# A transformer block on one core: x turned without its norm scale, the scale applied where projections leave PSUM

## The chip, the core and the metric

The kernel runs on 1 NeuronCore of one Trainium2 chip. The metric is device time in microseconds (us) of one execution, as the median of several runs. TensorE (PE) multiplies into PSUM; ScalarE (ACT), VectorE (DVE) and GpSimd (POOL) do the rest; SyncE's queue (SP) issues nearly all loads. The kernel is written by hand engine by engine, and the engines meet at semaphores.

## What is computed

One layer over 256 tokens of width 2048 in float32: a norm, one wide projection `h @ w_in` (14,376 columns), three attention branches, gates, an output projection, and a mixture of 32 experts. Cut to what matters here:

```python
def rmsnorm(x, g):
    y = xf * lax.rsqrt(jnp.mean(xf * xf, axis=-1, keepdims=True) + EPS)
    return (y * g.astype(jnp.float32)).astype(x.dtype)

h = rmsnorm(x, norm1_g)
proj = h @ w_in
(mq, mk, mv, nq, nkv, ng, gq, gk, gv, ga, gg, mg) = jnp.split(proj, offsets, axis=-1)
...   # three attentions o_m, o_n, o_g
gates = jax.nn.sigmoid(mg.reshape(B, S, N_BRANCH, D_MODEL))
merged = gates[:, :, 0] * (o_m @ w_br_moba) + ...
x = x + merged @ w_out
x = x + hier_moe(rmsnorm(x, norm2_g), ...)
return rmsnorm(x, final_norm_g)
```

With r the factor of a token, 1/sqrt(mean(x*x) + EPS), each row of `proj` is r times the row of `(x * g) @ w_in`.

## The kernel before, in words

**Tiles.** The 256 tokens are two tiles of 128 (TT = 2), the width 16 slices of 128 (KT = 16). Products need more than one pass for accuracy: each float32 operand is split into a high part, rounded to the fast type (made by ACT), and the rest, its low part (made by DVE), and `mm3` (L663 to L665) multiplies high by high, low by high, and high by low.

**Start.** SP loads the two tiles of x into xs, then three small inputs (g1row, perow, barow), the small weights wsm (40 columns: the inputs of the gates) and the first weight units. TensorE turns the small rows (L638 to L640); ACT copies them out (L1199). For each tile ACT squares and sums x (L1196), DVE makes the mean (L1514), ACT the root (L1201), DVE the reciprocal (L1516) and then the product xn = x * r (L1519); of tile 1 ACT does the second half (L1203). TensorE turns xn (`turn_x`, L645, 32 turns, two slices of 128 features in a PSUM bank). ACT writes hThi, the high part times g (L1212), DVE hTlo (L1527), two each for a bank; from the fifth bank on TensorE waits for DVE's low parts four banks back (s_hlo). After the third bank both make the parts of wsm. Then the small projection of 40 columns, 48 matmuls, and smT, its copy on ACT (L1235).

**Units.** The weights of the projection come in units of 1 MB in a ring of three places. For each unit SP loads, ACT makes whi (L1220), which waits until TensorE has used the unit three before (s_use), DVE makes wlo (L1535, s_lo), and TensorE does 48 matmuls of 256 columns (or 24 of 512). SP loads the next unit of a place when DVE has made the low part of the one in it (L415 and L418). Twenty groups of two units are feature-major (features on partitions, tokens along the free axis): for 15 of them there are loops of three groups a turn, the last five stand in a list of steps that `schedule()` writes. A finished group of two blocks (128 x 512) is copied from one of three PSUM banks into fm by ACT (`evac_fm`, L1229). Then come 7 token-major groups (14 copies on ACT, L1299) and 12 merged groups whose gates are 24 sigmoids on ACT (L1258).

**Order around them.** Between the units of the last feature-major groups stand the gate steps: "gat" (turns of smT), "z" (matmuls L878, then DVE from L1605 to L1615 with two functions of ACT between, then the next low part). The first reader of fm on TensorE waits for all its groups. After the output projection the experts' weights stream (L484).

Of the kernel before, what the change touches and what calls it, by code (L numbers as in the profile page):

```python
# [12 lines left out]
P = 128  # L13
T = 256
# [167 lines left out]
def build(nc, x, norm1_g, w_in, cmp_pe, cmp_w1, cmp_w2, gla_wa, gla_ba, gla_norm_g, w_br_moba, w_br_nsa,  # L182
          w_br_gla, w_out, norm2_g, rg_w, rg_b, re_w, re_b, e_gate, e_up, e_down, final_g, out):
    SCHED = schedule()
    with ExitStack() as ctx:
# [107 lines left out]
        ssx, rx = sm(3514, 4), sm(3518, 4)  # L293
        ssg, rg = sm(3522, 8), sm(3530, 8)
# [55 lines left out]
        s_ssx, s_ms, s_sq, s_rx, s_xnA = (sem(n) for n in ("s_ssx", "s_ms", "s_sq", "s_rx", "s_xnA"))  # L350
        s_dve, s_act, s_pl, s_tmp = sem("s_dve"), sem("s_act"), sem("s_pl"), sem("s_tmp")
        s_xn, s_rowT, s_rowC = sem("s_xn"), sem("s_rowT"), sem("s_rowC")
# [279 lines left out]
        def _(pe):  # L632
# [3 lines left out]
            pe.wait_ge(s_ident, 1)  # L636
            pe.wait_ge(s_rows, 48)
# [4 lines left out]
            def turn_x(i, t):  # L642

                for k in (2 * i, 2 * i + 1):
                    last = nc.tensor.transpose(ps[:, 4 + i % 4, (k % 2) * T + t * P:(k % 2) * T + t * P + P],  # L645
                                               xn[:, t, k * P:k * P + P], ident)
                return last

            pe.wait_ge(s_xn, 1)
            for i in range(4):  # L650
                turn_x(i, 0)
            pe.wait_ge(s_xn, TT)
            for i in range(4):
                turn_x(i, 1).then_inc(s_xT, 1)
            pe.wait_ge(s_xnA, 1)
            for i in range(4, KT // 2):
                pe.wait_ge(s_hlo, i - 3)
                turn_x(i, 0)
                turn_x(i, 1).then_inc(s_xT, 1)
# [49 lines left out]
            for g in range(3):  # L709
                for half in range(2):  # L710
                    fm_group_half(g, g, half)
            with pe.Fori(1, G_LOOP // 3) as j:
# [469 lines left out]
        def _(act):  # L1182
# [11 lines left out]
            for t in range(TT):  # L1194
                act.wait_ge(s_x[t], 16)
                A(ar(TM0 + 2048 * t, D), xs[:, t, :], ACT.Square, accum_out=ssx[:, t:t + 1]).then_inc(s_ssx, 1)  # L1196
                if t == TT - 1:
                    act.wait_ge(s_rowT, 1)
                    A(cols3, ps[:, 3, 0:84], ACT.Copy).then_inc(s_rowC, 1)  # L1199
                act.wait_ge(s_ms, t + 1)  # L1200
                A(rx[:, t:t + 1], ssx[:, 2 + t:3 + t], ACT.Sqrt).then_inc(s_sq, 1)  # L1201
            act.wait_ge(s_rx, TT)
            nc.scalar.mul(xn[:, 1, D // 2:D], xs[:, 1, D // 2:D], rx[:, 3:4]).then_inc(s_xnA, 1)  # L1203
            act.wait_ge(s_rowC, 1)

            for i in range(KT // 2):
                if i == 3:
                    act.wait_ge(s_wsm, 32)
                    A(wsm_hi, wsm, ACT.Copy).then_inc(s_wsh, 1)
# [3 lines left out]
                ins.then_inc(s_hhi, 1)  # L1213

# [11 lines left out]
            def evac_fm(g, gi):  # L1226

                act.wait_ge(s_use, g * 2 + 2)
                A(fm_flat[:, bass.ds(g * 512, 512)], ps[:, gi, :], ACT.Copy).then_inc(s_ev, 1)  # L1229

            high_part_at(0)
            high_part_at(1)
            high_part_at(2)
            act.wait_ge(s_smp, 1)
            A(smT, ps[0:40, 3, 0:T], ACT.Copy).then_inc(s_sma, 1)  # L1235

            for g in range(3):
# [3 lines left out]
                evac_fm(g, g)  # L1241
            with act.Fori(1, G_LOOP // 3) as j:
                for gi in range(3):
# [3 lines left out]
                    evac_fm(j * 3 + gi, gi)  # L1247

            def sigmoids(cg):

                for t in range(TT):
# [6 lines left out]
                    A(sg[t], ps[:, t, :], ACT.Sigmoid).then_inc(s_sig, 1)  # L1258
# [7 lines left out]
            for step in SCHED:  # L1266
# [4 lines left out]
                if step[0] == "fm" and step[2] == 1:  # L1271
                    evac_fm(step[1], step[1] % 3)
                elif step[0] == "gat":
# [17 lines left out]
                elif step[0] == "tm" and step[1] % 4 == 3:  # L1291
                    g = step[1] // 4
                    dst, c = (mv, g) if g < 2 else (gv, g - 2) if g < 4 else (kv35, 0) if g == TM_KV else (gg, g - 5)
                    for t in range(TT):
# [4 lines left out]
                        A(dst[:, t, c * W:c * W + W], ps[:, (TT * g + t + 2) % 3, :], ACT.Copy).then_inc(s_ev, 1)  # L1299
# [190 lines left out]
        def _(dve):  # L1490
# [21 lines left out]
            for t in range(TT):  # L1512
                dve.wait_ge(s_ssx, t + 1)
                v.tensor_scalar(ssx[:, 2 + t:3 + t], ssx[:, t:t + 1], 1.0 / D, EPS, ALU.mult, ALU.add).then_inc(s_ms, 1)  # L1514
                dve.wait_ge(s_sq, t + 1)
                v.reciprocal(rx[:, 2 + t:3 + t], rx[:, t:t + 1]).then_inc(s_rx, 1)  # L1516
                dve.wait_ge(s_rx, t + 1)
                n = D if t == 0 else D // 2
                v.tensor_scalar(xn[:, t, 0:n], xs[:, t, 0:n], rx[:, 2 + t:3 + t], None, ALU.mult).then_inc(s_xn, 1)  # L1519
            dve.wait_ge(s_rowC, 1)  # L1520
            for i in range(KT // 2):
                if i == 3:
                    dve.wait_ge(s_wsh, 1)
                    v.tensor_tensor(wsm_lo, wsm, wsm_hi.bitcast(F32), ALU.subtract).then_inc(s_wsl, 1)
# [5 lines left out]
                ins.then_inc(s_hlo, 1)  # L1530

# [8 lines left out]
            for u in range(2 * G_LOOP // 5 + 2):  # L1540
                rest_at(u)
            with dve.Fori(1, G_LOOP // 3) as j:
                for i in range(2, 8):
                    rest(j * 6 + i, i % 3, i % 3)
# [414 lines left out]
```

## Time and profile before

| what | value |
|---|---|
| median of 3 runs | 1932.92 us (1931.38 to 1933.36) |
| the profiled execution, its own time | 1932.48 us |
| its span, first to last instruction | 1930.5 us |
| busy: PE, DVE, ACT, POOL | 1603.8, 609.9, 500.0, 10.8 us |
| memory | 580.08 MB, mean 300 GB/s |

A busy share says how long an engine worked, not whether its work was waited for. The page's slices show where the engines and the memory are full; the waits say who was late; the timeline is a list of instructions in order of time, those of a kind merged (xcount), with the idle time ahead of them and what ended it in brackets. The own time of one matmul in such a row is longer than its step to the next, as matmuls overlap.

### The profile page before, as it was taken

Reading aid. Unit: us, or ns where it says so; the run is one execution under the profiler, and the core shown is the slowest. Engines: PE = TensorE matmul, PEld = TensorE weight load, DVE = VectorE, ACT = ScalarE, POOL = GpSimd, SP = SyncE. Lnnn points to the kernel's source line nnn. Section 1 sums busy time; section 2 is a strip of 40 time slices with the busy share of each in tenths; the row PEclk is TensorE's granted clock in tenths of the full one; section 3 lists DMA queues with packets and bytes.
Section 4 is the critical chain, followed back from the end, with each engine's and each line's share of the span. In section 5 each row is a group of like instructions: output and inputs, shape, how many; then the busy total and the mean of one; then the engine's idle time right before and its main releaser. Section 6 shows DMA issues by size and latency. Waiting matters only on the chain.

```text
span 1930.5 us, 22141 instructions
## 1 busy us (share of the span) xinstructions
PE 1603.8 (83%) x9471; PEld 1061.6 (55%) x9471; DVE 609.9 (32%) x785; ACT 500.0 (26%) x600; POOL 10.8 (1%) x42
## 2 busy tenths in 40 slices
PE   7999999999999999999997657566675666756667
PEld 7999988888888888888863113121121211212112
DVE  4444566545555554555531101001010010100102
ACT  5334444445564433343430000000000000000002
POOL 2000000000000000000000000000000000000000
PEclk9999999999999999999999788888686787877888
DMA  7565554654335555556999999999999999999996
GB/s 241 188 195 195 175 174 158 191 175 139 123 131 175 196 190 190 187 196 230 365 355 421 421 421 421 421 421 421 421 422 421 420 421 421 421 421 421 421 421 268
DMA packets 175018, 580.08 MB, mean 300 GB/s; under 512 B 17625, under 2 KB 63165, under 8 KB 126161
## 3 DMA queue, kind: packets, MB, share of 16 engines
q1 hardware_dynamic: 174784, 578.27, 77.7%
q8 instruction: 68, 1.11, 0.2%
q10 hardware_dynamic: 144, 0.52, 0.1%
q14 instruction: 22, 0.17, 0.0%
HBM read 576.66 MB, written 2.10 MB: 300 GB/s over the span
## 4 chain that ended last, share of the span: by engine, by line
PE 57%; DMA 23%; SPq 18%; DVE 1%; issue 1%; ACT 0%; DVEq 0%; ACTq 0%
SPq L484 18%; PE ps L663 15%; PE ps L664 15%; PE ps L665 15%; DMA at<-in_expert_w_down_dram 10%; DMA at<-in_expert_w_up_dram 7%; DMA at<-in_expert_w_gate_dram 5%; PE ps L1074 4%; PE ps L1123 2%; PE ps L774 1%; PE ps L802 1%; PE ps L730 1%; PE ps L744 0%; DMA at<-in_gla_ba_dram 0%; PE ps L1040 0%
## 5 line engine op out<-in xcount | busy, mean ns | idle before, releaser
L1074 PE MATMUL ps<-at,at 128*32 128x512 f32 x2048 | 327.0, 798 | 215.0 <-DMA at<-in_expert_w_up_dram 116.7
L1535 DVE TENSOR_TENSOR wlo<-at,whi 128x2048 fp32r<-128x2048 f32 x156 | 357.0, 2291 | 346.9 <-ACT whi L1220 346.9
L1220 ACT ACTIVATE whi<-at 128x2048 fp32r<-128x2048 f32 x156 | 298.3, 1915 | 304.9 <-PE ps L665 295.0
L1074 PEld LDWEIGHTS ps<-at,at 128*32 128x32 f32 x2048 | 82.7, 140 | 454.8 <-issue 348.8
L663 PE MATMUL ps<-whi,hThi 128*128 128x512 f32 x608 | 241.8, 398 | 0.0
L664 PE MATMUL ps<-wlo,hThi 128*128 128x512 f32 x608 | 238.0, 391 | 0.0
L665 PE MATMUL ps<-whi,hTlo 128*128 128x512 f32 x608 | 237.5, 391 | 0.0
L1123 PE MATMUL ps<-at,at 128*32 128x512 f32 x992 | 156.2, 787 | 86.0 <-DMA at<-in_expert_w_down_dram 82.5
L663 PE MATMUL ps<-hThi,whi 128*128 128x256 f32 x640 | 177.3, 277 | 1.0 <-DVE wlo L1535 1.0
L664 PE MATMUL ps<-hTlo,whi 128*128 128x256 f32 x640 | 177.0, 277 | 0.0
L665 PE MATMUL ps<-hThi,wlo 128*128 128x256 f32 x640 | 177.0, 277 | 0.0
L1891 DVE TENSOR_TENSOR at<-at,ps 128x512 f32<-128x512 f32 x8 | 5.5, 688 | 517.0 <-PE ps L1074 517.0
L1123 PEld LDWEIGHTS ps<-at,at 128*32 128x32 f32 x992 | 36.7, 139 | 199.8 <-DMA at<-in_expert_w_down_dram 99.9
L665 PEld LDWEIGHTS ps<-whi,hTlo 128*128 128x128 f32 x608 | 114.1, 188 | 25.9
L663 PEld LDWEIGHTS ps<-whi,hThi 128*128 128x128 f32 x608 | 114.3, 188 | 23.9
L1440 ACT ACTIVATE at<-ps 128x512 f32<-128x512 f32 x8 | 4.8, 597 | 473.0 <-PE ps L1074 473.0
L664 PEld LDWEIGHTS ps<-wlo,hThi 128*128 128x128 f32 x608 | 114.4, 188 | 23.0
L1907 DVE TENSOR_TENSOR at<-at,ps 128x512 f32<-128x512 f32 x64 | 43.9, 687 | 262.1 <-PE ps L1143 262.1
L663 PEld LDWEIGHTS ps<-hThi,whi 128*128 128x128 f32 x640 | 120.3, 188 | 1.6 <-DVE wlo L1535 1.2
L665 PEld LDWEIGHTS ps<-hThi,wlo 128*128 128x128 f32 x640 | 120.3, 188 | 0.0
L664 PEld LDWEIGHTS ps<-hTlo,whi 128*128 128x128 f32 x640 | 120.1, 188 | 0.0
L1464 ACT ACTIVATE at<-ps 128x512 f32<-128x512 f32 x32 | 19.1, 596 | 256.3 <-PE ps L1123 200.8
(296 smaller groups left out, 1530.3 us busy)
## 6 DMA issues: line engine op xcount, KB each, us to landing
at<-in_expert_w_gate_dram SPq DMA_DIRECT2D x128, 1024.0 KB, 26.3
at<-in_expert_w_down_dram SPq DMA_DIRECT2D x128, 1024.0 KB, 26.3
at<-in_expert_w_up_dram SPq DMA_DIRECT2D x125, 1024.0 KB, 25.6
at<-in_w_in_dram SPq DMA_DIRECT2D x112, 1024.0 KB, 4.9
at<-in_w_out_dram SPq DMA_DIRECT2D x16, 1024.0 KB, 8.9
at<-in_w_br_moba_dram SPq DMA_DIRECT2D x8, 1024.0 KB, 5.2
at<-in_w_br_gla_dram SPq DMA_DIRECT2D x8, 1024.0 KB, 5.1
at<-in_w_br_nsa_dram SPq DMA_DIRECT2D x8, 1024.0 KB, 5.1
```

The costliest lines, as they stand in the source:

```text
L484: sp.dma_start(bay[slot][:, e], src).then_inc(s_land[slot], 16)
L663: mm(o, ah, bh, start=start, stop=False)
L664: mm(o, ah, bl, start=False, stop=False)
L665: return mm(o, al, bh, start=False, stop=stop)
L730: mm(ps[:, 6, P:3 * P], q[:, P:T], k, start=True, stop=False)
L774: mm(o, v[:, 0], pt[:, 0:T], start=kind == "moba", stop=False)
L802: last = mm(later(ps[:, 4 + t, h * P:h * P + P], lv), g[:, h, t * P:t * P + P], later(g[:, h, t * P:t * P + P], lv), start=True, stop=True)
L1074: last = mm(ps[SLOTS * e:SLOTS * e + SLOTS, i % 2, :], xgT[:, k, SLOTS * e:SLOTS * e + SLOTS], (spare if (BAYS * n + i, e) == SPARE_PART e ...
L1123: last = mm(ps[SLOTS * e:SLOTS * e + SLOTS, 2 + c, :], hmid[:, j, SLOTS * e:SLOTS * e + SLOTS], w[:, e, c * W:c * W + W], start=j == 0, st ...
L1220: A(whi[:, slot], raw[:, rslot], ACT.Copy).then_inc(s_hi, 1)
L1535: v.tensor_tensor(wlo[:, slot], raw[:, rslot], whi[:, slot].bitcast(F32), ALU.subtract).then_inc(s_lo, 1)
L1907: v.tensor_tensor(xc, xc, ps[:, 6 + t, :], ALU.add).then_inc(s_add, 1)
```

## The change

- x is loaded where xn stood (`xn[:, t, :]`) and turned as it is; g1row is loaded ahead of x. xs and the products of L1519 and L1203 go, and with them the semaphores s_rx, s_xnA and s_xn.
- TensorE first does 24 matmuls of ident by ident whose result nobody reads, then the row turns, then waits for both tiles and turns the banks in order.
- hThi and hTlo now hold x * g without r. The parts of wsm are made after the fourth bank instead of the third.
- ACT squares tile 0 at the start, but tile 1 only after whi of unit 0; one root for both. DVE makes mean and reciprocal after wlo of unit 0.
- After unit 0 TensorE writes r of all tokens to every partition (two matmuls of a broadcast column by ident); DVE copies it to r_all, and makes smT with it.
- `evac_fm` moves from ACT to DVE, as a product with r_all. Token-major copies and sigmoids stay on ACT and take r as their scale.

```diff
@@ sync
+            sp.dma_start(g1row, norm1_g[0].rearrange("(k p) -> k p", p=P)).then_inc(s_rows, 16)
             for t in range(TT):
-                sp.dma_start(xs[:, t, :], x_v[t]).then_inc(s_x[t], 16)
-            sp.dma_start(g1row, norm1_g[0].rearrange("(k p) -> k p", p=P)).then_inc(s_rows, 16)
+                sp.dma_start(xn[:, t, :], x_v[t]).then_inc(s_x[t], 16)
@@ tensor
             pe.wait_ge(s_ident, 1)
+            for i in range(24):
+                mm(ps[:, 0, 0:P], ident, ident, start=True, stop=True)
             pe.wait_ge(s_rows, 48)
...
+            for t in range(TT):
+                pe.wait_ge(s_x[t], 16)
+            for i in range(KT // 2):
+                if i >= 4:
+                    pe.wait_ge(s_hlo, i - 3)
                 for k in (2 * i, 2 * i + 1):
...
                     fm_group_half(g, g, half)
+                    if g == 0 and half == 0:
+                        pe.wait_ge(s_r1, 1)
+                        for t in range(TT):
+                            last = mm(ps[:, 7, t * P:t * P + P], rx[:, 2 + t:3 + t].to_broadcast([P, P]), ident,
+                                      start=True, stop=True)
+                        last.then_inc(s_rbp, 1)
@@ scalar
-            act.wait_ge(s_rx, TT)
-            nc.scalar.mul(xn[:, 1, D // 2:D], xs[:, 1, D // 2:D], rx[:, 3:4]).then_inc(s_xnA, 1)
...
             high_part_at(0)
+            square_x(1)
+            act.wait_ge(s_ms, 1)
+            A(rx[:, 0:TT], ssx[:, 2:2 + TT], ACT.Sqrt).then_inc(s_sq, 1)
             high_part_at(1)
             high_part_at(2)
-            act.wait_ge(s_smp, 1)
-            A(smT, ps[0:40, 3, 0:T], ACT.Copy).then_inc(s_sma, 1)
...
-                    A(sg[t], ps[:, t, :], ACT.Sigmoid).then_inc(s_sig, 1)
+                    A(sg[t], ps[:, t, :], ACT.Sigmoid, scale=rx[:, 2 + t:3 + t]).then_inc(s_sig, 1)
...
-                        A(dst[:, t, c * W:c * W + W], ps[:, (TT * g + t + 2) % 3, :], ACT.Copy).then_inc(s_ev, 1)
+                        nc.scalar.mul(dst[:, t, c * W:c * W + W], ps[:, (TT * g + t + 2) % 3, :], rx[:, 2 + t:3 + t]).then_inc(s_ev, 1)
@@ vector
+            def evac_fm(g, gi):
+
+                dve.wait_ge(s_use, g * 2 + 2)
+                v.tensor_tensor(fm_flat[:, bass.ds(g * 512, 512)].rearrange("p (b t) -> p b t", t=T),
+                                ps[:, gi, :].rearrange("p (b t) -> p b t", t=T),
+                                r_all.unsqueeze(1).to_broadcast([P, 2, T]), ALU.mult).then_inc(s_ev, 1)
...
+            rest_at(0)
+            rms_scale(ssx, rx, D, s_ssx, s_ms, s_sq, TT, TT, s_r1)
+            rest_at(1)
+            dve.wait_ge(s_rbp, 1)
+            v.tensor_copy(r_all, ps[:, 7, 0:T]).then_inc(s_rb, 1)
+            rest_at(2)
+            dve.wait_ge(s_rb, 1)
+            v.tensor_tensor(smT, ps[0:40, 3, 0:T], r_all[0:40, :], ALU.mult).then_inc(s_sma, 1)
```

How the instructions stand on each engine now, without times. TensorE at the program's start, before (first fence) and now:

```order
L638 MATMUL ps<-at_128_49,at_128_90 128x16
L639 MATMUL ps<-at_128_49,at_128_91 128x64
L640 MATMUL ps<-at_128_49,at_128_92 128x4
L645 MATMUL ps<-at_128_49,at_4096_65 128x128 x32
L663 MATMUL ps<-hThi,wsm_hi 40x256
```

```order
L639 MATMUL ps<-at_128_49 128x128 x24
L641 MATMUL ps<-at_128_49,at_128_90 128x16
L642 MATMUL ps<-at_128_49,at_128_91 128x64
L643 MATMUL ps<-at_128_49,at_128_92 128x4
L652 MATMUL ps<-at_128_49,at_4096_65 128x128 x32
L658 MATMUL ps<-hThi,wsm_hi 40x256
```

at_128_49 is ident, at_4096_65 is xn. The 24 new matmuls stand ahead of the row turns; the 32 turns of x are as many as before.

ACT at the start, before and now (at_4096_50 is xs, at_640_89 the small weights, at_6144_56 the ring of loaded weights):

```order
L1196 ACTIVATE at_2048_58,at_4_111<-at_4096_50 128x2048
L1201 ACTIVATE at_4_112<-at_4_111 128x1
L1196 ACTIVATE at_2048_59,at_4_111<-at_4096_50 128x2048
L1199 ACTIVATE at_84_105<-ps 128x84
L1201 ACTIVATE at_4_112<-at_4_111 128x1
L1203 ACTIVATE at_4096_65<-at_4096_50,at_4_112 128x1024
L1212 ACTIVATE hThi<-ps,at_84_105 128x256 x6
L1209 ACTIVATE wsm_hi<-at_640_89 128x640
L1212 ACTIVATE hThi<-ps,at_84_105 128x256 x10
L1220 ACTIVATE whi<-at_6144_56 128x2048 x3
```

```order
L1199 ACTIVATE at_2048_58,at_4_111<-at_4096_65 128x2048
L1203 ACTIVATE at_84_105<-ps 128x84
L1209 ACTIVATE hThi<-ps,at_84_105 128x256 x8
L1213 ACTIVATE wsm_hi<-at_640_89 128x640
L1209 ACTIVATE hThi<-ps,at_84_105 128x256 x8
L1220 ACTIVATE whi<-at_6144_56 128x2048
L1199 ACTIVATE at_2048_59,at_4_111<-at_4096_65 128x2048
L1229 ACTIVATE at_4_112<-at_4_111 128x2
L1220 ACTIVATE whi<-at_6144_56 128x2048 x7
```

One square, one root and the half product have left the way to hThi; the second square and the root stand behind the first whi, and no copy stands between the whi that follow.

DVE from its eighth low part to the third evacuation, now (at_256_113 is r_all, at_256_97 smT, at_10240_57 fm); before, the low parts L1535 stood there without anything between:

```order
L1514 TENSOR_TENSOR wsm_lo<-at_640_89,wsm_hi 128x640
L1508 SCALAR_TENSOR_TENSOR hTlo<-ps,at_84_105,hThi 128x256 x8
L1526 TENSOR_TENSOR wlo<-at_6144_56,whi 128x2048
L1494 TENSOR_SCALAR at_4_111<-at_4_111 128x2
L1496 RECIPROCAL at_4_112<-at_4_112 128x2
L1526 TENSOR_TENSOR wlo<-at_6144_56,whi 128x2048
L1535 COPY at_256_113<-ps 128x256
L1526 TENSOR_TENSOR wlo<-at_6144_56,whi 128x2048
L1538 TENSOR_TENSOR at_256_97<-ps,at_256_113 40x256
L1526 TENSOR_TENSOR wlo<-at_6144_56,whi 128x2048
L1519 TENSOR_TENSOR at_10240_57<-ps,at_256_113 128x512
L1526 TENSOR_TENSOR wlo<-at_6144_56,whi 128x2048 x2
```

Mean and reciprocal, the copy of r, smT and one evacuation for each group have come between the low parts.

## Rows read from the trace of the kernel before

**Rows 1.** The page's 40 slices: busy tenths of TensorE, memory traffic

```profile
PE   7999999999999999999997657566675666756667
...
GB/s 241 188 195 195 175 174 158 191 175 139 123 131 175 196 190 190 187 196 230 365 355 421 421 421 421 421 421 421 421 422 421 420 421 421 421 421 421 421 421 268
```

**Rows 2.** Waits of TensorE: us in total, times, longest us

```profile
PE ps L638 <- DMA at<-in_gla_ba_dram: 9.4, 1, 9.4
PE ps L663 <- DVE wlo L1535: 1.0, 1, 1.0
...
PE ps L938 <- ACT at L1351: 0.8, 1, 0.8
```

**Rows 3.** Waits of the SP queue, 860 to 960 us

```profile
SPq L418 <- DVE wlo L1535: 58.4, 12, 6.3
```

**Rows 4.** Timeline of TensorE's start: start us, us, what, idle before

```profile
9.43 0.26 PE L638 MATMUL ps<-at,at 16*128 16x16 f32 x1 [9.43 <-DMA at<-in_gla_ba_dram]
...
10.11 3.94 PE L645 MATMUL ps<-at,at 128*128 128x128 f32 x16
14.84 2.79 PE L645 MATMUL ps<-at,at 128*128 128x128 f32 x12 [0.80 <-DVE hTlo L1527]
...
18.60 0.56 PE L663 MATMUL ps<-hThi,wsm_hi 128*40 128x256 f32 x1
...
19.79 0.28 PE L665 MATMUL ps<-hThi,wsm_lo 128*40 128x256 f32 x1
...
24.83 0.28 PE L663 MATMUL ps<-hThi,whi 128*128 128x256 f32 x1
```

**Rows 5.** Timeline of ACT's start

```profile
5.68 1.91 ACT L1196 ACTIVATE at<-at 128x2048 f32<-128x2048 f32 x1 [3.37 <-DMA at<-in_x_dram]
...
12.87 2.29 ACT L1212 ACTIVATE hThi<-ps,at 128x256 fp32r<-128x256 f32 x6 [0.49 <-PE ps L645]
15.02 0.77 ACT L1209 ACTIVATE wsm_hi<-at 128x640 fp32r<-128x640 f32 x1
15.64 3.06 ACT L1212 ACTIVATE hThi<-ps,at 128x256 fp32r<-128x256 f32 x8
...
19.71 5.52 ACT L1220 ACTIVATE whi<-at 128x2048 fp32r<-128x2048 f32 x3
```

**Rows 6.** Timeline of DVE's start

```profile
8.34 1.29 DVE L1519 TENSOR_SCALAR at<-at,at 128x2048 f32<-128x2048 f32 x1
...
13.82 2.44 DVE L1527 SCALAR_TENSOR_TENSOR hTlo<-ps,at,hThi 128x256 fp32r<-128x256 f32 x6 [1.80 <-ACT hThi L1212]
16.18 0.81 DVE L1524 TENSOR_TENSOR wsm_lo<-at,wsm_hi 128x640 fp32r<-128x640 f32 x1
...
21.66 6.70 DVE L1535 TENSOR_TENSOR wlo<-at,whi 128x2048 fp32r<-128x2048 f32 x3 [0.75 <-ACT whi L1220]
```

**Rows 7.** Timeline of the SP queue: issue of g1row, of the small weights, of unit 0

```profile
1.72 0.43 SPq L408 DMA_DIRECT2D at<-in_norm_g_dram  x1
...
3.87 4.25 SPq L412 DMA_DIRECT2D at<-in_w_in_dram  x1
8.16 3.73 SPq L415 DMA_DIRECT2D at<-in_w_in_dram  x3
```

**Rows 8.** DMA issues from 0 to 8.2 us: KB each, us from issue to landing

```profile
at<-in_w_in_dram SPq DMA_DIRECT2D x1, 1024.0 KB, 6.8
at<-in_w_in_dram SPq DMA_DIRECT2D x1, 192.0 KB, 7.4
```

**Rows 9.** Timeline of TensorE: plain fp32 matmuls of the last level

```profile
349.51 1.06 PE L807 MATMUL ps<-at 128*128 128x128 f32 x8
```

**Rows 10.** Timeline of GpSimd: ident written

```profile
1.24 0.29 POOL L589 TENSOR_SCALAR_AFFINE_SELECT at<-at 128x128 f32<-128x128 f32 x1 [0.23 <-POOL at L588]
```

**Rows 11.** A group by line of DVE, 0 to 930 us: count, busy us, mean ns

```profile
L1623 DVE SCALAR_TENSOR_TENSOR at<-ps,at 128x512 f32<-128x512 f32 x2 | 1.3, 680 | 0.0
```

**Rows 12.** Timeline of one unit in the feature-major stage: high part and low part

```profile
161.04 1.92 ACT L1220 ACTIVATE whi<-at 128x2048 fp32r<-128x2048 f32 x1 [2.94 <-PE ps L665]
163.00 2.29 DVE L1535 TENSOR_TENSOR wlo<-at,whi 128x2048 fp32r<-128x2048 f32 x1 [2.57 <-ACT whi L1220]
```

**Rows 13.** Timeline of DVE at the gate step z

```profile
212.80 1.66 DVE L1605 TENSOR_SCALAR at<-ps,at 128x256 f32<-128x256 f32 x4 [3.27 <-PE ps L878]
```

More of the change, by code:

```diff
@@ L640, in _ @@
             nc.tensor.transpose(ps[:, 3, 80:84], barow, ident[0:GH, 0:GH]).then_inc(s_rowT, 1)
-            def turn_x(i, t):
-                for k in (2 * i, 2 * i + 1):
[L645 to L659, printed above, removed]
+            for t in range(TT):
[3 more added lines that the diff above has]
+                    pe.wait_ge(s_hlo, i - 3)
+                for k in (2 * i, 2 * i + 1):
+                    for t in range(TT):
+                        last = nc.tensor.transpose(ps[:, 4 + i % 4, (k % 2) * T + t * P:(k % 2) * T + t * P + P],
+                                                   xn[:, t, k * P:k * P + P], ident)
+                last.then_inc(s_xT, 1)
             def mm3(o, ah, al, bh, bl, start, stop):
@@ L1193, in _, with square_x @@
             A(root_warm[:, 0:1], ident[:, 0:1], ACT.Sqrt)
-            for t in range(TT):
+            def square_x(t):
                 act.wait_ge(s_x[t], 16)
[L1196 to L1201, printed above, removed]
-            act.wait_ge(s_rx, TT)
-            nc.scalar.mul(xn[:, 1, D // 2:D], xs[:, 1, D // 2:D], rx[:, 3:4]).then_inc(s_xnA, 1)
+                A(ar(TM0 + 2048 * t, D), xn[:, t, :], ACT.Square, accum_out=ssx[:, t:t + 1]).then_inc(s_ssx, 1)
+            square_x(0)
+            act.wait_ge(s_rowT, 1)
+            A(cols3, ps[:, 3, 0:84], ACT.Copy).then_inc(s_rowC, 1)
             act.wait_ge(s_rowC, 1)
             for i in range(KT // 2):
-                if i == 3:
-                    act.wait_ge(s_wsm, 32)
-                    A(wsm_hi, wsm, ACT.Copy).then_inc(s_wsh, 1)
                 act.wait_ge(s_xT, i + 1)
@@ L1213, in _ @@
                 ins.then_inc(s_hhi, 1)
+                if i == 3:
+                    act.wait_ge(s_wsm, 32)
+                    A(wsm_hi, wsm, ACT.Copy).then_inc(s_wsh, 1)
             def high_part(u, slot, rslot, landed, back=2):
@@ L1270, in _ @@
                     high_part_at(u + 2)
-                if step[0] == "fm" and step[2] == 1:
-                    evac_fm(step[1], step[1] % 3)
-                elif step[0] == "gat":
+                if step[0] == "gat":
                     act.wait_ge(s_gaT, 1)
@@ L1530, in _ @@
                 ins.then_inc(s_hlo, 1)
+                if i == 3:
+                    dve.wait_ge(s_wsh, 1)
+                    v.tensor_tensor(wsm_lo, wsm, wsm_hi.bitcast(F32), ALU.subtract).then_inc(s_wsl, 1)
+            def evac_fm(g, gi):
[3 more added lines that the diff above has]
+                                r_all.unsqueeze(1).to_broadcast([P, 2, T]), ALU.mult).then_inc(s_ev, 1)
             def rest(u, slot, rslot):
@@ L1600, in _ @@
                     rest_at(u + 2)
+                if step[0] == "fm" and step[2] == 1:
+                    evac_fm(step[1], step[1] % 3)
                 if step[0] == "z":
```

36 lines of the change are left out of this document (14 added, 22 removed).

## The prediction

> **What bounds the kernel now.** I read the page's slices first. TensorE is at nine tenths or more until the 24th of 40 slices, and from the 20th the memory traffic rises to 365 and then a steady 421 GB/s [rows 1]. So there are two halves: a TensorE half of some 930 us, and a half in which expert weights stream at a constant rate, which fewer instructions on ACT or DVE can't shorten. Second, TensorE's waits in the first half: 9.4 us for the first rows from memory, then 1.0 for a low part and 0.8 for a copy on ACT [rows 2]. No wait names the evacuations of the projection (L1229). Third, whether the stream starts by TensorE's clock or its own: SP issues the first expert loads between the w_out loads of L418, and these waited 58.4 us for DVE's low parts [rows 3], which follow TensorE's units. So a microsecond saved before 900 us should come off the end whole.
>
> What is left is the start. In TensorE's timeline small rows are turned at 9.43, x from 10.11 and again from 14.84, the small projection runs from 18.60 and the first big unit from 24.83 [rows 4]. Beside it, ACT makes high parts from 12.87 and starts the first weight part at 19.71 [rows 5]; DVE makes that unit's low part from 21.66. Three low parts take 6.70 us, 2.23 each [rows 6], so the first is there at 23.89: TensorE itself is last, by 0.9.
>
> **The change, step by step.** Times are those of the profiled execution (span 1930.5, its own time 1932.48, 0.44 below the median of 1932.92).
>
> *Loads.* g1row goes ahead of x on SP. Its issue is 0.43 us [rows 7], and the two small loads that TensorE waits for stand behind x on the same full DMA engines, so I move their landing by that: first row turn at 9.86. The bound from below is 0, as the bytes are the same. All loads after these keep their place on SP. The first weight part lands 6.8 us after its issue at 8.16, at 15.0, and is wanted at 17.7, below; the small weights, issued by 3.87, land after 7.4, at 11.3 [rows 7, 8], and are wanted at 13.9.
>
> *Twenty-four idle multiplications.* A plain fp32 matmul is two records: L807 stands four times in the order and eight times in the trace. Its eight take 1.06 us, the last one's own time 0.27: 0.11 apart [rows 9]. That is the upper clock (2.4 GHz). At the lower (1.2 GHz) twelve turns of x take 2.79 with 0.42 for the last: 0.215 apart [rows 4]. So the 24 take 5.4 us or 10.3. They start at about 1.6, when ident is written (1.24 and 0.29 [rows 10]), and end between 7.0 and 11.9. Neither end is nearer; I take the middle, 9.5, before the rows, so nothing on the path.
>
> *Row turns and x turns.* The three row turns took 0.68 us (9.43 to 10.11) at the lower clock; half of it gives 10.20. The first four turns of x at 0.11, and 0.27 for the last, are out at 10.8. They no longer wait for sums, root and scaling. ACT's first high part starts at 10.85, where it was 12.87: 2.0 us.
>
> *ACT's chain.* Eight high parts take 3.06 [rows 5], to 13.9; wsm_hi 0.77, to 14.7; eight more, 17.7. Here they ended at 19.71. whi of unit 0 takes 1.92, to 19.6; wlo 2.23, to 21.9.
>
> *DVE and TensorE beside it.* DVE's eight low parts at 0.41 (six in 2.44) end at 14.9, wsm_lo (0.81) at 15.7, the others at 19.0 [rows 6]: never late. The small projection's 48 matmuls start at 15.8. Between its sixth at 19.79 and the big unit at 24.83 lie 43 steps, 0.117 each [rows 4], so 5.6 in all: 21.4. Now wlo is last, by 0.5, and the first big unit starts at 21.9 against 24.83: **2.9 us earlier**.
>
> *What was moved behind.* The second square, mean, root and reciprocal stand between unit 0's and unit 1's parts. The same four took 2.66 us, from 5.68 on ACT to 8.34 on DVE [rows 5, 6]. ACT: 19.6, root done 22.3, whi of unit 1 to 24.2, its wlo at 26.5. TensorE ends unit 0 at 27.5: 1.0 us to spare. Broadcasting r is two plain fp32 matmuls, four records at 0.11, **0.4 us on the path**, since TensorE is never idle there. DVE waits for them, copies them out (0.4, like a low part of 256 columns), and only then makes wlo of unit 2: 30.6, wanted at 33.5. Behind that stand smT (0.4) and, by DVE's signal, SP's loads of units 4 and 5, needed five units of 5.6 us after the first; none is late.
>
> *Evacuations.* Twenty leave ACT for DVE. A DVE product of 512 columns out of PSUM with a broadcast operand takes 0.68 (L1623) [rows 11]: 13.6 us more on DVE. They cost nothing, because DVE is idle 2.57 us ahead of a low part, for ACT's high part [rows 12], and the evacuation fits beside that high part, which itself starts sooner. If that cover were gone it would be 0.6 for each of 20. At the gate step (z) DVE is idle 3.27 us before L1605 [rows 13], room for group 16's evacuation. The 1.0 us that TensorE waits after it comes from the chain that starts there, at 212.80, and that chain keeps its instructions. The 14 token-major copies and 24 sigmoids only gain a scale operand, as the high parts of x have one: 0.
>
> Sum: 2.9 - 0.4 = 2.5 us. Profiled time 1930.0, median **1930.4**.
>
> **A rule against it.** The pace rose by the record at 19.79, 1.2 us after the first real matmul (18.60), with turns ahead of it since 14.84 [rows 4]. The Trainium skill, TensorE: Matmul & The Clock Gate, "Part 4: PE-mode transpose", says that turns by TensorE don't count as business for its clock gate. By that rule our rise would owe little to the turns, and the forecast would be rival B; by the row, the turns helped, and it stays A.
>
> **Rivals.**
> A, the sum above: 0.55.
> B, the upper clock is lost again while TensorE turns x in stretches. The place is the small projection: the first high part comes 0.5 later, its 48 matmuls start at 16.3; at 0.117 all through it is A, at 0.215 they end at 26.6. With half of them slow: 24.3, and with 0.4 for r a gain of 0.1, 1932.8; with all slow 1935.1. For it: a gap of 0.80 stands between the turns [rows 4]. Against it: the rise right after such a stretch. 0.14.
> C, slower: the 24 multiplications stay at the lower clock and hold up the row turns. The place is TensorE's queue ahead of L638. Each microsecond past 9.86 comes off the gain, and past 12.4 it is a loss even if all after it is quick. At 11.9, 2.0 are lost and B's late high part too; the small projection starts at 18.3, half of it slow ends at 26.3, 1.9 us later than now with r: 1934.8. 0.06.
> D, the time saved doesn't reach the end, since the stream sets its own start: 1932.9. The 58.4 us of SP's waits speak against it. 0.08.
> E, slower: DVE falls behind in the feature-major stage and each of 20 evacuations makes TensorE 0.6 late: +12, 1942.4. It needs low parts less than 0.7 us ahead of their unit. A high part starts at 161.04, as a unit ends, its low part is there at 165.3 [rows 12], and its unit comes two units (2 x 5.6 us) after 161: over 6 us ahead. 0.04.
> F, more: the rows don't land later (0.4), and both waits in the middle go, as ACT is freer: 4.7, 1928.2. For the 0.8 nothing on ACT near it gets shorter, so this is an end. 0.13.
>
> **How the numbers follow.** A measurement of this kernel can tell 0.2%, 3.9 us. A, B's middle and D are within it. A third of F and 0.05 from A's own tail are over it: faster 0.09. Slower takes E and the worst of B and C: 0.07. Same: 0.84. The range goes from F's 1928.2 to 1933.2, which takes in D and most of B; E, C and the ends of B and F stay outside, less than 2 in 10.
>
> **What would show it.** Right: the 24 multiplications end before 9.9; ACT's first high part near 10.9 and first whi near 17.7; the first big unit near 21.9 after a short wait for wlo; two broadcast matmuls near 27.5; the wait near 222 still 1.0; expert loads 2.5 us earlier. Wrong: small projection at 0.215 (B); row turns past 10.3 (C); the same first half but the same end (D); TensorE waiting for wlo group after group (E); the middle waits gone (F).

## The result, and the profile after

The changed kernel takes **1937.8 us** (median of 8 runs, 1936.5 to 1940.6), the kernel before beside it 1931.8 (8 runs, 1930.5 to 1933.4): a ratio of 1.0033, 95% interval 1.0025 to 1.0042. So it is 6 us slower, where 2.5 us less were forecast. Its profiled execution took 1940.57 us, its span is 1938.8; before it was 1930.5.

The start came out as it was worked out. TensorE's timeline after, which answers to [rows 4] (start us, us, what, idle before):

```profile
1.58 8.47 PE L639 MATMUL ps<-at 128*128 128x128 f32 x48 [1.58 <-POOL at L590]
9.98 0.23 PE L641 MATMUL ps<-at,at 16*128 16x16 f32 x1
...
10.49 1.97 PE L652 MATMUL ps<-at,at 128*128 128x128 f32 x16
13.14 3.01 PE L652 MATMUL ps<-at,at 128*128 128x128 f32 x16 [0.68 <-DVE hTlo L1508]
16.22 0.31 PE L658 MATMUL ps<-hThi,wsm_hi 128*40 128x256 f32 x1
16.37 0.28 PE L659 MATMUL ps<-hTlo,wsm_hi 128*40 128x256 f32 x1
...
22.00 0.39 PE L658 MATMUL ps<-hThi,whi 128*128 128x256 f32 x1
```

The small projection starts at 16.22 (18.60 before) and the first big unit at 22.00 (24.83): 2.8 us earlier. ACT and DVE behind it, which answer to [rows 5, 6]:

```profile
11.25 3.02 ACT L1209 ACTIVATE hThi<-ps,at 128x256 fp32r<-128x256 f32 x8 [0.41 <-PE ps L652]
...
17.59 2.03 ACT L1220 ACTIVATE whi<-at 128x2048 fp32r<-128x2048 f32 x1
```

```profile
19.65 2.29 DVE L1526 TENSOR_TENSOR wlo<-at,whi 128x2048 fp32r<-128x2048 f32 x1 [0.35 <-ACT whi L1220]
...
28.21 0.42 DVE L1535 COPY at<-ps 128x256 f32<-128x256 f32 x1 [1.75 <-PE ps L710]
```

Then r is broadcast (L710), and from there the trace differs from all that was expected. TensorE after, around that place:

```profile
27.34 0.28 PE L659 MATMUL ps<-hTlo,whi 128*128 128x256 f32 x1
27.46 0.28 PE L660 MATMUL ps<-hThi,wlo 128*128 128x256 f32 x1
27.57 0.60 PE L710 MATMUL ps<-at,at 128*128 128x128 f32 x4
27.93 0.36 PE L658 MATMUL ps<-hThi,whi 128*128 128x256 f32 x1
```

The broadcast itself costs what it was priced at: its four records take the stream from 27.57 to 27.93. But far behind it, in the middle of the feature-major stage, the two kernels run the same matmuls at two paces. After, and then before:

```profile
59.82 0.28 PE L658 MATMUL ps<-hThi,whi 128*128 128x256 f32 x1
...
60.17 0.28 PE L658 MATMUL ps<-hThi,whi 128*128 128x256 f32 x1
...
60.52 0.28 PE L658 MATMUL ps<-hThi,whi 128*128 128x256 f32 x1
```

```profile
59.86 0.28 PE L663 MATMUL ps<-hThi,whi 128*128 128x256 f32 x1
...
60.20 0.28 PE L663 MATMUL ps<-hThi,whi 128*128 128x256 f32 x1
...
60.54 0.28 PE L663 MATMUL ps<-hThi,whi 128*128 128x256 f32 x1
```

Six steps take 0.70 us after and 0.68 before, and the rows give each matmul the same 0.28 of its own. Two hundredths in six steps look like rounding; groups and a window over the stage show that they aren't. The last figure of a group but one is the mean own time in ns, 281 after and 276 before:

```profile
L658 PE MATMUL ps<-hThi,whi 128*128 128x256 f32 x451 | 126.7, 281 | 0.0
```

```profile
L663 PE MATMUL ps<-hThi,whi 128*128 128x256 f32 x468 | 129.2, 276 | 0.0
```

Busy time of TensorE with the count of its matmuls, the granted clock (third), DMA share and GB/s, after and then before:

```profile
31.00:190.00 159.00, 159.00 (x1353) 1.00 0.61 192
```

```profile
31.00:190.00 159.00, 159.00 (x1406) 1.00 0.61 196
```

TensorE is busy for all 159 us in both, at a granted clock of 1.00 (2.4 GHz) in both; it gets through 1353 matmuls instead of 1406. By starts twelve steps apart the step is 117.8 ns against 113.3. Units 1 to 31 of the feature-major stage are 31 x 48 steps; 4.5 ns more on each is 6.7 us. That is the loss: the turns of the small projection, TensorE's next landmark (L872, L871 before), come at 203.4 instead of 199.0, 4.4 later, though unit 1 had started 2.4 earlier (27.93 and 30.28). The difference is 4.8 in the output projection, at the turn of g2r (921.0 and 916.2), and 6.6 at the first expert matmul (1004.6 and 998.0), because TensorE now also waits 1.8 us between the two. Its waits after, which answer to [rows 2], and then those from 880 to 1000 us alone:

```profile
PE ps L658 <- DVE wlo L1526: 3.2, 2, 1.8
PE ps L639 <- POOL at L590: 1.6, 1, 1.6
...
PE ps L939 <- ACT at L1343: 0.8, 1, 0.8
```

```profile
PE ps L658 <- DVE wlo L1526: 1.8, 1, 1.8
```

The 1.8 are new. The rest stands at the gate step, where a wait of 1.0 stood before. It costs nothing more: from the start of z (L879, L878 before) to the first matmul behind the wait both kernels take 14.54 us (214.71 to 229.25, 210.77 to 225.31). The end, 1938.8 against 1930.5, is 8.3 later in these two executions; some 1.8 of that came after the first expert matmul, a stretch that took from 930.3 (e4) to 934.2 us (after) in the seventeen profiles of this case. The profiled execution of after is the longest of its eight runs, 2.8 above their median.

### The profile page after: what moved, and what is told of

Same layout as the page of the kernel before. It is cut to its first block, busy times and chain, and to the rows that moved or that the text cites. A ratio compares the mean times of both kernels' runs of the same rounds, so it can differ in the third digit from the quotient of the medians.

```text
span 1938.8 us, 22240 instructions
## 1 busy us (share of the span) xinstructions
PE 1614.1 (83%) x9523; PEld 1072.5 (55%) x9523; DVE 622.0 (32%) x803; ACT 491.6 (25%) x577; POOL 9.4 (0%) x42
## 4 chain that ended last, share of the span: by engine, by line
PE 54%; SPq 25%; DMA 18%; DVE 1%; issue 1%; ACT 0%; DVEq 0%; POOL 0%; ACTq 0%; POOLq 0%
SPq L485 24%; PE ps L658 14%; PE ps L660 14%; PE ps L659 14%; DMA at<-in_expert_w_up_dram 10%; DMA at<-in_expert_w_down_dram 6%; PE ps L1075 3%; DMA at<-in_expert_w_gate_dram 3%; PE ps L1124 1%; PE ps L775 1%; PE ps L803 1%; PE ps L731 1%; SPq L517 1%; PE ps L639 0%; PE ps L745 0%
```

## Experiments

The column to read first is the count of matmuls from 31 to 190 us: it came out as 1405 or 1406 (113.3 ns a step) or as 1353 (117.8), and nothing between. "Times from 1936" are the runs of a kernel at 1936 us or more. The kernel before, run beside them, had one time of 124 there.

```
kernel                     median   times from 1936  count, time of the profiled run
before                     1931.5 to 1932.3   1 of 124   1406  1932.48
after                      1937.80            8 of 8     1353  1940.57
f0 after, again            1938.38            6 of 7     1353  1939.26
f6 after, 16 idle          1937.87            7 of 10    1353  1938.45
f5 before + broadcast      1938.26            7 of 7     1353  1939.72
e3 after + hold            1932.81            1 of 10    1406  1931.95
f4 after, plain operand    1931.26            1 of 11    1353  1941.38
e2 after, no broadcast     1931.33            1 of 10    1406  1931.01
e4 after, by turns         1932.59            0 of 10    1405  1928.99
g1 e4, x first             1933.49            3 of 10    1406  1931.02
g3 after, dense r          1931.74            2 of 10    1406  1932.01
e1 before + 2 matmuls      1932.68            0 of 10    1405  1932.86
h3 before + r moving       1933.54            0 of 11    1405  1931.55
g2 before, g1row first     1932.45            0 of 10    1405  1933.18
g4 before + 24 idle        1934.01            1 of 10    1405  1933.30
h1 e4, loads split         1929.73            1 of 12    1406  1928.70
h2 before, loads split     1931.68            0 of 11    1405  1930.76
```

### The broadcast, or the evacuations: e1 to e4

Theory 1: what stands between unit 0 and unit 1 on TensorE sets the pace. Theory 2: the evacuations that now run on DVE slow it. e1 puts two plain multiplications into the kernel before:

```diff
+  if g == 0 and half == 0:
+      for t in range(TT):
+          mm(ps[:, 7, t * P:t * P + P], ident, ident, start=True, stop=True)
```

> The kernel before, with two plain fp32 128x128 matmuls (ident by ident, into the unused bank 7) between unit 0 and unit 1, nothing else. In the changed kernel's trace a matmul of the feature-major stage follows the one before it after 117.9 ns from the broadcast of r (27.6 us) to the gate step; before it was 113.3 ns there. Theory 1, the plain fp32 matmuls between the units throw TensorE into the slower pace: the stretch from unit 1 to the first gate step shows 117.9 ns, 31 units x 48 x 4.6 ns = 6.9 us and 0.4 for the matmuls: +7.3 us. Theory 2, the slower pace comes from the evacuations on DVE or from unscaled operands: 113.3 ns here, and +0.4 us.

1932.68, ratio 1.0004 (0.9994 to 1.0013), count 1405. Two plain multiplications of ident alone don't do it.

e2 takes the broadcast out of the changed kernel; r_all is filled with 1.0, so the norm scale of the feature-major results and of the small projection is left out (diffs from here on are shortened):

```diff
-  pe.wait_ge(s_r1, 1)
-  last = mm(ps[:, 7, t * P:t * P + P], rx[:, 2 + t:3 + t].to_broadcast([P, P]), ident, ...)
...
-  dve.wait_ge(s_rbp, 1)
-  v.tensor_copy(r_all, ps[:, 7, 0:T])
+  dve.wait_ge(s_use, 1)
+  v.memset(r_all, 1.0)
```

> The changed kernel without the two broadcast matmuls; DVE fills r_all with 1.0 after unit 0, so the feature-major results and the small projection are left without their norm scale. All evacuations stay on DVE. Theory 1 (the broadcast matmuls set the pace): 113.3 ns from unit 1 to the gate step, 7.3 us less than the changed kernel, near 1930.5 or a little below, and below the kernel before. Theory 2 (DVE's evacuations): 117.9 ns stays, 0.4 us less.

1931.33, 0.9999 (0.9988 to 1.001), count 1406. All evacuations still run on DVE: theory 2 falls, and the loss goes with the broadcast.

e3 keeps the broadcast and adds one wait behind it:

```diff
   last.then_inc(s_rbp, 1)
+  pe.wait_ge(s_rb, 1)
```

> The changed kernel, and TensorE waits after the broadcast until DVE has copied r out (about 0.7 us of idle time) before unit 1. Both waits after which the pace was 113.3 ns (225.3 in the trace before, 22.0 in the changed one) followed idle time for DVE. Theory 1a (a queue that runs empty behind the broadcast and fills again during a wait): 113.3 ns after it, 6.9 - 0.7 = 6 us less than the changed kernel. Theory 1b (each break picks one of two paces by some alignment): either pace, no rule. Theory 2: 117.9 ns and +0.7 us.

1932.81, 1.0008 (0.9998 to 1.0018), count 1406. A pause of 0.5 us before unit 1 brings the old pace back.

e4 broadcasts the same column by turns instead of plain multiplications, two records instead of four:

```diff
-  last = mm(..., rx[:, 2 + t:3 + t].to_broadcast([P, P]), ident, start=True, stop=True)
+  last = nc.tensor.transpose(..., rx[:, 2 + t:3 + t].to_broadcast([P, P]), ident)
```

> The changed kernel with the two broadcasts of r as turns (two records) instead of plain matmuls (four records). Theory 1a: the turns are short too and empty the queue, 117.9 ns stays, 0.2 us less. Theory 1b: either pace; if 113.3 ns, 7 us less. Theory 2: 117.9 ns, 0.2 us less.

1932.59, 1.0002 (0.9992 to 1.0012), count 1405. So not "a broadcast", but this form of it.

### Which property of the broadcast: f0, f4, f5, f6, g3, h3

f0 is the changed kernel once more.

> The changed kernel unchanged, for a second trace. Theory 1b in the form that the pace behind the broadcast is settled by the program: 117.9 ns from unit 1 to the gate step again, and no run near 1931. In the form that it is drawn anew each time: some runs near 1931, and perhaps 113.3 ns.

1938.38, 1.0024 (1.001 to 1.0037), count 1353. One of seven runs took 1930.16: the same program now and then runs without the loss.

f4 multiplies ident by ident in the same place, with r_all filled with 1.0 (it leaves out the same scale as e2):

```diff
-  last = mm(ps[:, 7, t * P:t * P + P], rx[:, 2 + t:3 + t].to_broadcast([P, P]), ident,
+  last = mm(ps[:, 7, t * P:t * P + P], ident, ident,
-  v.tensor_copy(r_all, ps[:, 7, 0:T])
+  v.memset(r_all, 1.0)
```

> The changed kernel, where the two matmuls between units 0 and 1 take ident as both operands instead of the broadcast column of r (stationary operand with stride 0), and DVE fills r_all with 1.0 when they are done: the feature-major results and the small projection are left without their norm scale. If reading the column with stride 0 puts TensorE into the slower pace: 113.3 ns, near 1931 to 1932. If any two plain fp32 matmuls at this place of this kernel do it: 117.9 ns, near 1937.5.

Median 1931.26, 0.9994 (0.9984 to 1.0003); but its profiled run took 1941.38, with a count of 1353, and was already at 117.8 ns in unit 0. So the slow pace isn't tied to the broadcast: a version of the change can draw it without, rarely, and the broadcast makes it the rule. A single profile would have told the opposite of the ten other runs.

f5 puts the broadcast, and nothing else of the change, into the kernel before:

```diff
+  if g == 0 and half == 0:
+      pe.wait_ge(s_rx, TT)
+      for t in range(TT):
+          mm(ps[:, 7, t * P:t * P + P], rx[:, 2 + t:3 + t].to_broadcast([P, P]), ident, start=True, stop=True)
```

> The kernel before with the same two matmuls as the change has, the broadcast column of r by ident, into the unused bank 7 between units 0 and 1, nothing else. If the stride 0 operand is the cause: 117.9 ns, 7.3 us more than before. If the place in time or the instructions around it are: 113.3 ns and 0.4 us more, as with two matmuls of ident by ident.

1938.26, 1.003 (1.0018 to 1.0042), seven of seven times from 1937.57. The whole loss, out of two multiplications whose result nobody reads. From its window and its timeline around the place:

```profile
31.00:190.00 159.00, 159.00 (x1353) 1.00 0.61 187
```

```profile
28.70 0.28 PE L665 MATMUL ps<-hThi,wlo 128*128 128x256 f32 x1
...
29.72 0.28 PE L665 MATMUL ps<-hThi,wlo 128*128 128x256 f32 x1
29.84 0.60 PE L715 MATMUL ps<-at,at 128*128 128x128 f32 x4
...
30.40 0.28 PE L664 MATMUL ps<-hTlo,whi 128*128 128x256 f32 x1
...
31.46 0.28 PE L664 MATMUL ps<-hTlo,whi 128*128 128x256 f32 x1
```

Nine steps take 1.02 us ahead of L715 (28.70 to 29.72) and 1.06 behind it (30.40 to 31.46): 113.3 ns and 117.8. The pace changes at that place.

f6 is the changed kernel with `range(16)` for `range(24)`.

> The changed kernel with 16 idle multiplications instead of 24 at the start. The 24 ended at 10.0 us and the rows were there at about 9.9 (there is no wait of TensorE for them), so at most 0.3 us is gained, or some lost if the upper clock comes later. The pace behind the broadcast: a cause that hangs on timing gives either pace, one in the code around the broadcast keeps 117.9 ns and about 1937.5.

1937.87, 1.0025 (1.0012 to 1.0039), count 1353. The 16 end at 8.1, TensorE waits 1.6 for the rows, and the row turns start at 9.64; with 24 they start at 9.98, right behind the last idle one, so the eight more held them up by 0.3. Still the first big unit starts at 22.0 with both, and the number of idle matmuls doesn't set the pace. With 16 the clock is lost for a while. TensorE by itself (busy with its count, granted clock, DMA share, GB/s):

```profile
8.00:10.00 2.00, 0.44 (x4) 1.00 0.97 130
10.00:12.00 2.00, 2.00 (x13) 0.65 1.00 114
12.00:14.00 2.00, 2.00 (x11) 0.50 1.03 348
14.00:16.00 2.00, 1.75 (x14) 1.00 1.08 368
```

The trace has the granted clock at 0.50 (1.2 GHz) from 10.60 to 14.01, right behind that wait, and the turns there are 0.21 apart instead of 0.11. ACT's first eight high parts took 3.33 us for 3.02, and its first whi came at 17.68, 0.1 later than with 24, although its first high part had come 0.3 earlier.

g3 has DVE write each r into a dense tile of 128 x 128, which the multiplications then read. Same values, same four records, same place:

```diff
+  v.tensor_copy(r_dense[:, t, :], rx[:, 2 + t:3 + t].to_broadcast([P, P])).then_inc(s_rd, 1)
...
-  pe.wait_ge(s_r1, 1)
+  pe.wait_ge(s_rd, TT)
-  last = mm(ps[:, 7, t * P:t * P + P], rx[:, 2 + t:3 + t].to_broadcast([P, P]), ident,
+  last = mm(ps[:, 7, t * P:t * P + P], r_dense[:, t, :], ident,
```

> The changed kernel, where DVE first writes r to a dense 128x128 tile for each token tile (two small copies behind the reciprocal), and TensorE's two plain fp32 matmuls take that tile as stationary operand: same values, same number of records, no stride 0. If the stride 0 load is what makes the slower pace likely: 113.3 ns in the trace or at least in most runs, 1931 to 1933. If the values of r or the place do: most runs at 1937 or more, as in the changed kernel.

1931.74, 1.0002 (0.9992 to 1.0013), count 1406, two of ten times from 1936. What does it is how the operand is read, not what it holds.

h3 is f5 with the operands exchanged, ident stationary and the column of r moving:

```diff
-  mm(ps[:, 7, t * P:t * P + P], rx[:, 2 + t:3 + t].to_broadcast([P, P]), ident, ...)
+  mm(ps[:, 7, t * P:t * P + P], ident, rx[:, 2 + t:3 + t].to_broadcast([P, P]), ...)
```

> The kernel before with two plain multiplications into an unused bank behind unit 0, ident stationary and the column of r moving, read with a step of 0. In f5 the column was stationary, and the median rose to 1938.3 in all of seven runs. If the stationary operand alone matters: pace 113.3, median 1932 to 1933. If a step of 0 on either side does it: pace 117.8 behind them, median near 1938.

1933.54, 1.001 (1.0001 to 1.0019), count 1405, none of eleven from 1936. Read with a step of 0 as the moving operand it is harmless to the pace. (The 2 us above the kernel before aren't in its profile, which ended at 1929.5; they stay unexplained.)

### Where the 2.5 us won at the start go: g1, g2, g4, h1, h2

A part of the 2.8 us by which the first big unit came earlier was the draw of one trace. In the kernel before it started at 24.83; in e1, f5, h2 and h3, which leave the start as it was, at 23.77, 24.38, 23.88 and 24.07. In the ten profiles of the changed kernel and its versions it starts between 21.46 and 22.04. What differs in the former is when the turns of x speed up from steps of 0.21 to 0.11: from 13.6 on in e1 and 13.4 in h2, not before 18.9 in f5 and 18.1 in h3, and in the kernel before not at all (19.75).

g2 puts g1row ahead of x in the kernel before; g1 puts it behind x again in e4.

> The kernel before with g1row loaded ahead of x, nothing else. If the order of the first loads decides the length of SP's issue of the router's weights: 10.8 us or more instead of 10.1, a wait of over 1 us in the output projection, and with the rows landing later about 1 us more than before. If not: 10.1 and at most 0.4 us more.

> The changed kernel with the broadcasts of r as turns, and with g1row loaded behind x again, as before. In the traces of the kernels with g1row first, SP's issue of the router's weights near 890 us takes 10.8 to 11.6 us, in those with x first 10.1, and TensorE then waits 1.4 to 1.9 us for a low part in the output projection, instead of 0 to 1.1. If the order of the first loads decides it: an issue of 10.1 here, the wait down to 1 or less, some 1 us less than with g1row first. If something else in the change does: 10.8 or more and no difference.

g2: 1932.45, 1.0002 (0.9992 to 1.0011); x is turned 0.3 later (10.4), yet the turns of the small projection come at 198.6, 0.4 before those of the kernel before. g1: 1933.49, 1.001 (0.9999 to 1.0022); its small projection starts at 15.85, 0.26 before e4's, and the turns of the small projection come at 196.18, again 0.26 before e4's. The order of those loads is worth nothing that shows in the medians. Nor does it set what both runs were made for: SP's issue of the router's expert weights took 10.19 us in g2 and 11.04 in g1, and TensorE waited 0.2 and 2.0 for a low part in the output projection.

g4 gives the kernel before the 24 idle multiplications:

```diff
+  for i in range(24):
+      mm(ps[:, 0, 0:P], ident, ident, start=True, stop=True)
```

> The kernel before with the 24 idle multiplications at its start, nothing else. They end at 10.0, 0.5 us after the rows would be there; then turns and the small projection run at the upper clock: 32 turns at 0.11 instead of 0.215, the small projection's first five matmuls too. x is still waited for with its scale. The first big unit comes at 23.9 to 24.3 (DVE's wlo is there at 23.9 in the trace before) instead of 24.83: 0.5 to 0.9 us less, so the larger part of the 2.8 us that the start gained belongs to the unscaled turns.

1934.01, 1.0008 (0.9998 to 1.0017): 1.7 above the kernel before beside it, where a gain was expected. Its windows (TensorE busy with its count, granted clock, DMA share, GB/s):

```profile
10.00:15.00 5.00, 2.50 (x21) 1.00 1.06 292
15.00:17.00 2.00, 1.62 (x11) 0.89 1.09 353
17.00:19.00 2.00, 1.38 (x7) 0.50 1.10 350
19.00:21.00 2.00, 2.00 (x11) 0.50 1.06 320
21.00:23.00 2.00, 2.00 (x11) 0.50 0.07 23
```

TensorE was busy for half of the time from 10 to 15, since its turns now run fast and wait, 1.1 us for the scaled x and 1.4 for a low part (and 0.8 for another, later). The granted clock falls to 0.50 (1.2 GHz) at 16.57, the small projection runs at 0.21 a step, and the turns of the small projection come at 200.5, 1.5 later than before. In the changed kernel the same window holds 4.07 us of work, and the clock stays at 1.00:

```profile
10.00:15.00 5.00, 4.07 (x31) 1.00 1.08 287
15.00:17.00 2.00, 1.80 (x15) 1.00 1.09 361
```

h1 takes e4 and splits the load of the router's expert weights, the second half behind the next load of w_out; h2 does it in the kernel before:

```diff
-  sp.dma_start(rw[:, :, 0:NE], ...)                 # i == 4
+  sp.dma_start(rw[:, 0:KT // 2, 0:NE], ...)         # i == 4
+  sp.dma_start(rw[:, KT // 2:KT, 0:NE], ...)        # i == 5, then g2r and the two biases
```

> The kernel of e4 (broadcast by turns), with the load of the router's expert weights in two halves of 5 to 6 us of issue each, the second behind the next load of w_out. If the long issue on SP is what takes 1.4 us of the saved time in the output projection: the wait for the low part there (1.4 in e4, 1.9 in g3) falls under 0.3, the first expert matmul comes near 995.5 (997.0 in e4), the median 1.5 below e4's, 1930 to 1931. If SP's issue is not what it waits for: the wait stays at 1.4 to 2.0, and the median at 1932 to 1933.

> The kernel before with the same split. Its profile shows no wait in the output projection, so both theories expect no change: first expert matmul at 998.0, median within 1 of the kernel before. If it gains 1.5 like h1, the split gains something else, and h1 says nothing of where the saved time went.

h1: 1929.73, ratio 0.9992 (0.9983 to 1.0001). h2: 1931.68, 1.0002 (0.9994 to 1.0011). The SP queue in e4, and then in h1:

```profile
891.73 10.81 SPq L517 DMA_DIRECT2D at<-in_router_expert_w_dram  x1
902.58 1.03 SPq L518 DMA_DIRECT2D at<-in_norm_g_dram  x1
...
904.60 0.98 SPq L419 DMA_DIRECT2D at<-in_w_out_dram  x2
```

```profile
891.44 11.05 SPq L517 DMA_DIRECT2D at<-in_router_expert_w_dram  x1
902.53 0.59 SPq L419 DMA_DIRECT2D at<-in_w_out_dram  x1
903.16 0.51 SPq L520 DMA_DIRECT2D at<-in_router_expert_w_dram  x1
```

The expectation was wrong on the size: half the load still occupies the queue for 11.05 us, and the other half for 0.51. But the load of w_out is issued at 902.53 instead of 904.60, and TensorE's wait in the output projection, 1.4 in e4, is gone. That SP's queue is what took the time is shown by that; why the first half stands there for 11 us is not. From h2 to h1 the lead is whole: 1.8 at the turns of the small projection (198.1, 196.3), 1.8 at the first expert matmul (997.1, 995.3), 1.8 at the end of the span (1928.8, 1927.0), 1.95 between the medians. The last stretch of a single profile scatters more than that (930.3 us in e4, 931.7 in h1 and h2), so for the end the medians count. The interval of h1 just reaches 1, so a gain of 1.8 us stands at the edge of what these runs can tell, 0.7 short of the 2.5 forecast, and with a change to the loads that the forecast did not have.

The wait isn't simply the price of coming early. The changed kernel passes 203.4 with 4.4 us lost and waits 1.8 all the same, and g4 waits 1.3. The ten profiles in which the undivided issue took 10.8 us or more all wait 1.3 to 2.0; in the five with 10.1 to 10.3 it is 0, 1.1, 0.4, 0.2 and 0 (before, e1, f5, g2, h3). What makes the issue longer wasn't found.

## Why the prediction was wrong

**The step that failed** is the price of the broadcast: "Broadcasting r is two plain fp32 matmuls, four records at 0.11, 0.4 us on the path, since TensorE is never idle there." The records cost that (27.57 to 27.93), but the sum had no term for the pace of what stands behind them: it put a change of pace at nothing, without a reason. Four and a half nanoseconds on 31 x 48 matmuls are 6.7 us, more than all that was won. f5 shows it alone in the kernel before; e2, e3, e4 and g3 take it away in nearly all runs, in four ways: by leaving the broadcast out, by a pause behind it, by turns, by a dense operand. Both paces stood in the trace of before: 113.3 ns up to 199.0 and, from the two turns of the small projection until 224, 117.8. Comparing starts over whole stretches would have shown that the pace of one and the same matmul changes at a short insertion; the forecast priced the insertion by its own records alone.

**The start was right in its result, in part by luck.** First big unit 21.9 forecast, 22.00 measured. Inside it, the idle matmuls ended at 10.0 instead of the 9.5 taken between two bounds, the row turns came at 9.98 instead of 9.86, and the first high part at 11.25 instead of 10.85. ACT's first whi still came at 17.59 for 17.7, since its chain ahead of it took 6.34 us instead of 6.85: the forecast added the times of merged rows, and each such row reaches past the start of the next. The two errors cancelled. **The moved chain and the evacuations** cost nothing, as said: unit 1 waited for no one, and DVE's idle time ahead of low parts stayed, with 0.69 us for an evacuation where 0.68 was taken from L1623 [rows 11, 12]. The wait at the gate step came out at 1.5 for 1.0, but the chain from z to the end of that wait kept its 14.54 us: TensorE ran at 113.3 ns instead of 117.8 ahead of it and waited the longer.

**"So a microsecond saved before 900 us should come off the end whole"** failed in part. In e3, e4 and g3 the lead of 2.0 to 2.6 us at 196 to 197 is cut in the output projection by waits of 1.5, 1.4 and 1.9, behind an SP queue that [rows 3] showed only as waiting for low parts. With that queue reordered the lead arrives (h1 against h2).

**The rivals.** B did not happen in the changed kernel: the steps of the small projection are 0.12 from its second matmul on. But what it names did happen close by: in f6 the clock was lost while TensorE turned x, from 10.60 to 14.01, and in g4 at 16.57, with 1.5 us lost; a chance of its own was well given. C happened only by the 0.3 that f6 shows, and the 24 ended at the upper clock. D holds for a part, above. E did not: DVE kept its idle time, and the loss came from TensorE alone. F did not: no wait in the middle went.

**The rule against it.** The Trainium skill, TensorE: Matmul & The Clock Gate, "Part 4: PE-mode transpose", says that a turn "doesn't count as PE-busy the same way", so that turns alone wouldn't bring the upper clock. The traces here speak against it. In f6 TensorE does nothing but turns from 9.64 to 16.01, and in that stretch the granted clock rises from 0.50 to 1.00 (14.01). In e1, g2 and h2 TensorE has done nothing but turns since the program's start when the trace first records a granted clock of 1.00, at 13.61, 13.66 and 13.39, and their steps go from 0.21 to 0.11. In h2 twelve of them then take 2.13 us, waits included, where the kernel before took 2.79 [rows 4]:

```profile
14.77 2.13 PE L649 MATMUL ps<-at,at 128*128 128x128 f32 x12 [1.02 <-DVE hTlo L1531]
```

The rise in the kernel before, at 19.75, had left that open. Turns alone don't make the clock safe either: it fell among them in f6 (10.60) and g4 (16.57), each time after waits, and stayed at 1.00 in the changed kernel from 9.98 to 16.22.

## What stays open

What keeps the slower pace up wasn't found. It starts at a break in the stream and ends only at another (before: from 199.0 to the wait at 224; after: from 27.57 to 203.4, and again from the wait at 227.5), though a break need not change it (the eight matmuls of z at 210.8 and 214.7 did not); it is drawn by chance now and then without the broadcast (f4's profile, g1's and g3's late runs), and a plain fp32 multiplication with a stationary operand read with a step of 0 makes it the usual draw: 28 of 32 runs of the four kernels that have one with unit 1 straight behind it, 9 of 73 of the other seven versions of the change. Apart from f5, the kernel before and its versions had 2 late times of 176, both under 1936.5, so something else in the change seems to make the slower pace a little more likely too; what, was not tested. That the late runs without a profile had the slower pace is inferred from their times; in the seventeen profiles, the count of 1353 and a time over 1938 always came together.

## What to carry to other kernels

When something short is put into a dense stream of matmuls, compare how many matmuls start in a long window behind it, not only what it takes itself; and read the same window of the kernel before at every break, since a pace that changes there once can change elsewhere. A column read with a step of 0 is better not the stationary operand of a plain fp32 matmul in such a stream: turn it, or copy it to a dense tile first. A lead in one stage can be lost behind a queue further on, so look at what is issued ahead of each load that would have to come earlier. And take the baseline of a short stretch from more than one trace: here the start of one and the same code ended anywhere between 23.8 and 24.8.

## What the runs showed of the hardware

- One fp32r matmul of 128 x 256 with its own weights has two steady steps at the same granted clock of 1.00: 113.3 and 117.8 ns, 4% apart, with mean own times of 276 and 281 ns. The Trainium skill, TensorE: Matmul & The Clock Gate, "Back-to-back issue gap", gives 262 cycles for 256 columns as the gap of a matmul by itself at the upper clock, by estimate 109 ns at 2.4 GHz, and says that in a stream weight load and matmul together set the spacing; the units here ran at 113.3 at best.
- Adding work ahead of TensorE's first turns can cost clock later: in g4 the idle multiplications brought 1.00, TensorE was then busy 2.50 of 5 us, and the clock fell to 0.50. The kernel before had no upper clock to lose there: its turns were 0.21 apart, though its window reads 1.00, since the trace's record of the granted clock starts only with the rise at 19.75.
- The granted clock rose to 1.00 in a stretch of nothing but turns (f6, 14.01).
- The SP queue stood for 10.8 to 11.1 us at one issue of router weights whether the transfer was whole (e4) or half (h1), for 10.1 in the kernel before (whole) and in h2 (half), and for 0.51 at the other half.
